# One weight tile per k for the latent and decay columns, in matmuls of 336 columns

## The chip, the cores and the metric

One Trainium2 chip, all 8 of its cores. Cores 0 to 3 work on one request group, cores 4 to 7 on the other; each core computes 128 of the 512 output rows of its group from the whole x of the group, and no core talks to another. The metric is device microseconds of the slowest core.

## The reference, cut to what matters

```python
h = rmsnorm(x, norm_mix_pre)
z = h @ w_in                     # 1024 rows of weights
cq, ckv, kr, hq, hff, hfb, hi, hg = split(z)   # 256, 128, 32, then five of 512 columns
a = rmsnorm(mla(cq, ckv, kr, ...))             # attention with latent keys and values
r = hgrn2(hq, hff, hfb, hi, hg, lbs, ...)      # f = lb + (1 - lb) * sigmoid(hff), recurrence in both directions
x = x + rmsnorm(concat(a, r) @ w_o)
x = x + rmsnorm(square(relu(rmsnorm(x) @ w_up)) @ w_down)
gate = sigmoid(x @ w_ple_gate)
x = x + rmsnorm((p @ w_ple) * gate)
```

`lbs` is a softmax over one entry, summed and reduced by its first, so it comes from a small tensor of 2 x 512. Everything is 32-bit float. D_MODEL is 1024, the feed-forward width 4096, the per-layer width 256.

## The kernel before

**Splitting.** Each product is made of three passes on TensorE: both operands are split into a high and a low part, and high x high, high x low and low x high are added in PSUM. ScalarE makes the high part of each weight tile (`high`, a rounding copy, L592), VectorE the low part (`low`, the rest, L845). Weights stream from DRAM into a ring of 7 raw slots of 1024 columns; SP issues the loads in the order of `TILES` and waits, per slot, for the low part of the tile that was there. Four pairs of high and low buffers (`PAIRS`) hold split tiles; ScalarE may fill one when TensorE has used the tile four places earlier.

**Order.** `schedule()` returns one list of steps, written out by hand; each engine runs through it and does its own part of each step. So the place of a step in the list sets its place in the queue of every engine that takes part in it.

**The front.** x is held transposed, 8 blocks k of 128 rows by 512 tokens. The step `xs` converts one block: ScalarE scales it and makes the high part `hh` (L614), VectorE the low part `hl` (L872). For each k TensorE then multiplies it with the latent columns (`lat`: 160 columns for each of the four chunks of 128 tokens, and 256 more, of cq, for chunk 0 alone) into banks 0 to 3, and with the `f` columns (512, for chunks 0 to 2) into banks 4 to 6. A `lat` tile and an `f` tile hold two k each and alternate in the stream; the first two tiles are loaded and split in halves, the first `lat` half from SP's queue, the first `f` half from ScalarE's. For k = 0, `first_rows` runs pass by pass over the four chunks (L1138). TensorE's first work are 22 matmuls of zeros (`WARMING`, L1292).

**Bounds.** The step `bounds` turns the small bounds tensor into its softmax: a subtraction on VectorE, Exp on ScalarE, a reciprocal, a product and a subtraction on VectorE. GpSimd then stores it and loads it back spread over all partitions; `spread` and the decays (`decay`) need it much later. It stands second in the list, and VectorE's subtraction, which waits for the tensor's load, ahead of the whole list.

**Squares.** `x_sq` squares a block of x on ScalarE (L617) and adds it on VectorE (L880). `x_sum` has TensorE add over partitions (L1300), in the list between the groups of k = 4, 5 and of k = 6, 7; `x_root` gives the row factors, on GpSimd. With them `lat_read` reads the latent rows, `sig` makes the sigmoid of the decays, `lat_turn` transposes the latent rows (the transposes of the rotary key columns are L1309).

**The end.** The gate product has two column halves of 512, four tiles each, in banks 2 and 3. Sigmoid, product with e, square and gain follow in `GATE_PIECES` of 512, 256 and 256 columns; GpSimd adds the three sums and takes the power (`root_of_parts`, L517 and L519), then VectorE makes y in two halves.

## Time and profile before

| | us |
|---|---|
| median of 3 runs | 272.17 (271.57 to 273.63) |
| profiled execution, its own time | 275.37 |
| its span, slowest core (core 4) | 273.5 |
| spans of the cores | 267.3 to 273.5 |
| TensorE busy | 258.6 |
| VectorE busy | 212.3 |
| ScalarE busy | 187.3 |
| DMA | 65.60 MB, mean 240 GB/s |

The span runs from the first to the last instruction of a core; the profiled execution's own time is 1.9 us more than its longest span. It is one execution, and 3.2 us above the median of the others. Busy times are those of core 4. The end of a matmul is modelled in the profile; for the cost of one in a row of them, the distance from start to start is read.

### The profile page before, as it was taken

The numbers are of one execution on the slowest core, as the hardware profiler recorded it, in microseconds if no ns is written. First come the engines' busy times: TensorE is split into PE (matmuls) and PEld (weight loads), VectorE is DVE, ScalarE is ACT, GpSimd is POOL, SyncE is SP. The second block draws the span as 40 slices with busy tenths as digits, with TensorE's granted clock in tenths as the row PEclk, the third lists the DMA queues.
The fourth block names the chain that finished last, engine by engine and source line by source line (L and its number), as shares of the span: only waits on it lengthen the run. The fifth ranks groups of instructions, "written<-read, shape, count | busy, mean of one in ns | idle before, by whom it ended". The sixth has DMA issues, their size and how long they took to land. (4 is left out here: it accounts for less than half of the span.)

```text
span 273.5 us, 3603 instructions; the slowest of 8 cores (267.3 to 273.5 us)
## 1 busy us (share of the span) xinstructions
PE 258.6 (95%) x1240; PEld 206.5 (75%) x1240; DVE 212.3 (78%) x271; ACT 187.3 (68%) x283; POOL 36.2 (13%) x47
## 2 busy tenths in 40 slices
PE   7889789999999999999999999999999999999990
PEld 6768688866577688889887768888888887888760
DVE  0665942789999956564799997989898989887963
ACT  2574924979489643452778898897889778774861
POOL 1100057201016000000030013030303000001002
PEclk9999959999999999999999999999999999999997
DMA  6999998598478306656259949999999999997002
GB/s 144 284 294 257 331 300 262 166 265 312 152 257 244 149 0 188 217 233 231 78 169 282 385 96 300 325 314 352 326 337 345 324 266 343 338 339 311 1 1 77
DMA packets 20050, 65.60 MB, mean 240 GB/s; under 512 B 2368, under 2 KB 3264, under 8 KB 20032
## 3 DMA queue, kind: packets, MB, share of 16 engines
q1 hardware_dynamic: 18272, 61.43, 68.9%
q10 hardware_dynamic: 1440, 3.28, 4.0%
q0 software_dynamic: 320, 0.66, 1.4%
q8 instruction: 10, 0.16, 0.3%
q14 instruction: 8, 0.07, 0.1%
HBM read 64.31 MB, written 0.53 MB: 237 GB/s over the span
## 5 line engine op out<-in xcount | busy, mean ns | idle before, releaser
L845 DVE TENSOR_TENSOR low<-raw,high 128x1024 fp32r<-128x1024 f32 (+2 forms) x110 | 132.1, 1229 | 23.8 <-ACT high L592 23.7
L592 ACT ACTIVATE high<-raw 128x1024 fp32r<-128x1024 f32 (+2 forms) x110 | 112.5, 1048 | 28.5 <-PE ps L1130 22.1
L1126 PE MATMUL ps<-high,hh 128*128 128x512 f32 (+2 forms) x116 | 49.4, 426 | 1.5 <-DVE low L845 1.5
L1128 PE MATMUL ps<-low,hh 128*128 128x512 f32 (+2 forms) x116 | 43.9, 379 | 0.0
L1130 PE MATMUL ps<-high,hl 128*128 128x512 f32 (+2 forms) x116 | 43.8, 378 | 0.0
L1126 PEld LDWEIGHTS ps<-high,hh 128*128 128x128 f32 x116 | 22.8, 196 | 8.1 <-DVE low L845 4.0
L1128 PEld LDWEIGHTS ps<-low,hh 128*128 128x128 f32 x116 | 22.8, 197 | 4.3 <-issue 1.4
L1130 PEld LDWEIGHTS ps<-high,hl 128*128 128x128 f32 x116 | 22.6, 195 | 4.1
L1130 PE MATMUL ps<-high,u_low 128*128 128x512 f32 x64 | 25.5, 398 | 0.0
L1126 PE MATMUL ps<-high,u_high 128*128 128x512 f32 x64 | 25.3, 396 | 0.0
L1128 PE MATMUL ps<-low,u_high 128*128 128x512 f32 x64 | 25.2, 394 | 0.0
L1126 PE MATMUL ps<-high,b_high 128*128 128x512 f32 x64 | 20.9, 407 | 0.5 <-DVE low L845 0.5
L1128 PE MATMUL ps<-low,b_high 128*128 128x512 f32 x64 | 20.2, 396 | 0.0
L1130 PE MATMUL ps<-high,b_low 128*128 128x512 f32 x64 | 20.1, 395 | 0.0
L1128 PEld LDWEIGHTS ps<-low,u_high 128*128 128x128 f32 x64 | 12.0, 188 | 3.0
L1130 PEld LDWEIGHTS ps<-high,b_low 128*128 128x128 f32 x64 | 12.0, 188 | 2.9
L1128 PEld LDWEIGHTS ps<-low,b_high 128*128 128x128 f32 x64 | 12.0, 188 | 2.9
L1130 PEld LDWEIGHTS ps<-high,u_low 128*128 128x128 f32 x64 | 12.0, 188 | 2.8
L1126 PEld LDWEIGHTS ps<-high,u_high 128*128 128x128 f32 x64 | 12.0, 188 | 2.8
L1126 PEld LDWEIGHTS ps<-high,b_high 128*128 128x128 f32 x64 | 11.3, 188 | 3.6 <-DVE low L845 1.3
L581 POOL TENSOR_TENSOR u_row<-rl 128x512 f32<-128x512 f32 x8 | 8.7, 1108 | 34.0 <-ACT rl L813 34.0
L688 ACT ACTIVATE prob<-ps,neg_max 128x512 f32<-128x512 f32 x8 | 5.5, 687 | 9.0 <-DVE neg_max L950 8.9
(218 smaller groups left out, 400.7 us busy)
## 6 DMA issues: line engine op xcount, KB each, us to landing
raw<-in_w_stream SPq DMA_DIRECT2D x105, 512.0 KB, 9.4
xt<-in_x_t SPq DMA_DIRECT2D x7, 256.0 KB, 11.3
gains<-in_gain_rows ACTq DMA_DIRECT2D x3, 512.0 KB, 5.9
raw<-in_w_stream SPq DMA_DIRECT2D x3, 416.0 KB, 12.3
w_q<-in_w_uq SPq DMA_DIRECT2D x1, 768.0 KB, 12.5
lb<-lb_kept POOLq DMA_DIRECT2D x1, 512.0 KB, 10.5
w_kv<-in_w_ukv SPq DMA_DIRECT2D x1, 512.0 KB, 13.7
k_t<-kr_t ACTq DMA_DIRECT2D x1, 512.0 KB, 8.8
```

The costliest lines, as they stand in the source:

```text
L581: pool.tensor_tensor(u_row[:, c % 2, :], rl[:, c % 2, :], rl[:, c % 2, :], ALU.mult).then_inc(u_made, 1)
L592: act.activation(high[n % PAIRS][:, cols], raw[slot][:, cols], ACT.Copy).then_inc(high_made, 1)
L688: act.activation(prob[:, h % 2, :], ps[:, h % 2, :], ACT.Exp, bias=small["neg_max"][:, h:h + 1], accum_out=small["p_sum"][:, h:h + 1]).the ...
L845: dve.tensor_tensor(low[n % PAIRS][:, cols], raw[raw_slot(n)[0]][:, cols], high[n % PAIRS][:, cols].bitcast(F32), ALU.subtract).then_inc(l ...
L1126: pe.matmul(out, act_high, w_high[:, cols], start=start, stop=False)
L1128: pe.matmul(out, act_high, w_low[:, cols], start=False, stop=False)
L1130: last = pe.matmul(out, act_low, w_high[:, cols], start=False, stop=stop)
```

## The change

- `lat` and `f` are loaded as one tile `both` per k, with f in columns 0 to 511 and the latent columns behind it, 928 in all, by two loads from SP. The stream in DRAM stays as it was, so each load takes half of a row block. Only k = 0 is split in two halves, the latent one first.
- `both_rows`: per k, first chunk 0 (416 latent columns), chunk 3 (160) and for chunks 1 and 2 one matmul of 336, the last 176 columns of f and the 160 latent ones, into banks 1 and 2; then f of chunk 0 (512) and the first 336 columns of f for chunks 1 and 2. For k = 0 `first_rows` stays as it is, and the 176 columns of f for chunks 1 and 2 come as matmuls of their own. `lat_done` is signalled after the first group of k = 7.
- The latent rows of chunks 1 and 2 are read from column 176 of their banks; `sig` of chunks 1 and 2 becomes two activations; the turned query goes to bank 3, and the waits for banks change with it.
- `xs.0` comes first, then the two halves; `bounds` comes after `xs.1` and the first square. The load of the bounds tensor is issued from ScalarE's queue after its first Exp; the first f half from SP's.
- The squares are spread between the tiles; `x_sum` stands between the two groups of k = 6. `WARMING` is 18.
- `value.1.7` comes ahead of `p_turn.0`, `value.2.0` ahead of `p_turn.1`.
- The second half of the gate product is made in two groups of 256 columns, in banks 3 and 6. The sums of the three pieces are added by VectorE (`gate_sum`).

```diff
-WARMING = 22
+WARMING = 18
...
+GATE_BANKS = (2, 3, 6)
...
+COUNT["both"] = KD
+KINDS = ["both", "g", "h", "q", "hg", "v", "wo", "ple", "up", "down", "gate"]
+TILES = [(k, j) for k in KINDS for j in range(COUNT[k])]
...
+OWN_LAT = LAT + Q_LORA
+BOTH = OWN_LAT + BANK
+SIDE = (LAT + BANK) // 2
+LAT_AT = (0, SIDE - LAT, SIDE - LAT, 0)
+SIG_DONE = {0: 1, 1: 3, 2: 5, 4: 6, 3: 7}
...
-    value.1.5 value.1.6 p_turn.0 log.1 p_copy.0 first.0 value.1.7 p_turn.1 first.1 value_read.1 mix_keys.1
-    p_copy.1 value.2.0 value.2.1 pv.0 score.2 k_sum max.2 exp.2 value.2.2 pv.1 score.3 level.0 max.3 exp.3
+    value.1.5 value.1.6 value.1.7 p_turn.0 log.1 p_copy.0 first.0 value.2.0 p_turn.1 first.1 value_read.1
+    mix_keys.1 p_copy.1 value.2.1 pv.0 score.2 k_sum max.2 exp.2 value.2.2 pv.1 score.3 level.0 max.3 exp.3
...
-    def both(j):
-
-        for i in range(2):
-            s.extend([("use", 2 * j, (None, i)), ("use", 2 * j + 1, (None, i))])
-
-    s += [("half", 0), ("bounds",), ("xs", 0), ("half", 1)]
-    split(0)
-    s.append(("xs", 1))
+    def both(*ks):
+
+        for k in ks:
+            s.extend([("use", k, (None, 0)), ("use", k, (None, 1))])
+
+    s += [("xs", 0), ("half", 0), ("half", 1), ("xs", 1), ("x_sq", 0), ("bounds",)]
     split(1)
     both(0)
     s.append(("xs", 2))
     split(2)
-    s.append(("xs", 3))
+    both(1)
+    s += [("xs", 3), ("x_sq", 1)]
     split(3)
-    both(1)
-    s += [("xs", 4), ("x_sq", 0)]
+    both(2)
+    s += [("xs", 4), ("x_sq", 2)]
     split(4)
-    s += [("xs", 5), ("x_sq", 1)]
+    both(3)
+    s += [("xs", 5), ("x_sq", 3), ("x_sq", 4)]
     split(5)
-    s += [("xs", 6), ("x_sq", 2)]
+    both(4)
+    s += [("xs", 6), ("x_sq", 5)]
     split(6)
-    s += [("xs", 7), ("x_sq", 3), ("x_sq", 4)]
+    both(5)
+    s += [("xs", 7), ("x_sq", 6)]
     split(7)
-    s += [("x_sq", 5), ("x_sq", 6), ("x_sq", 7)]
-    both(2)
-    s.append(("x_sum",))
+    s += [("x_sq", 7), ("use", 6, (None, 0)), ("x_sum",), ("use", 6, (None, 1))]
+    both(7)
     split(8)
     s.append(("x_root",))
     split(9)
-    s.append(("spread",))
-    s.append(("sig_table",))
-    both(3)
+    s += [("spread",), ("sig_table",)]
...
-    s += [(kind, i) for kind in ("gate_sig", "gate_mul", "gate_sq", "gate_gain") for i in (1, 2)]
-    s += [("gate_root",), ("y", 0), ("y", 1)]
+    s += [("gate_sig", 1), ("gate_sig", 2), ("gate_mul", 1), ("gate_mul", 2), ("gate_sq", 1), ("gate_sq", 2), ("gate_sum", 1)]
+    s += [("gate_gain", 1), ("gate_sum", 2), ("gate_root",), ("gate_gain", 2), ("y", 0), ("y", 1)]
...
-                cols = slice(tile_width(kind) // 2 if n < HALVED else 0, tile_width(kind))
-                sp.dma_start(raw[slot][:, cols], w_stream[STREAM_AT[kind] + j, :, cols]).then_inc(raw_loaded[slot], 16)
+                if kind == "both":
+                    done = half_loaded if n == 0 else (raw_loaded[slot], raw_loaded[slot])
+                    row, first = divmod(j, 2)
+                    lat = w_stream[STREAM_AT["lat"] + row, :, first * OWN_LAT:(first + 1) * OWN_LAT]
+                    f = w_stream[STREAM_AT["f"] + row, :, first * BANK:(first + 1) * BANK]
+                    sp.dma_start(raw[slot][:, BANK:BOTH], lat).then_inc(done[0], 16)
+                    sp.dma_start(raw[slot][:, 0:BANK], f).then_inc(done[1], 16)
...
             act.dma_start(xt[:, 0, :], x_t[0:P, :]).then_inc(x_loaded[0], 16)
-            act.dma_start(raw[1][:, 0:BANK], w_stream[STREAM_AT["f"], :, 0:BANK]).then_inc(half_loaded[1], 16)
-            act.dma_start(lb_small[:, :], hg_lb.rearrange("d (a b) -> (d a) b", b=64)).then_inc(lb_loaded, 16)
             act.wait_ge(filled, 3)
             act.activation(one_col[:, :], minus_half[:, 0:1], ACT.Exp)
+            act.dma_start(lb_small[:, :], hg_lb.rearrange("d (a b) -> (d a) b", b=64)).then_inc(lb_loaded, 16)
...
+                    if u in (1, 2):
+                        act.activation(decay[:, u, SIDE:BANK], ps[:, u, 0:SIDE - LAT], ACT.Sigmoid,
+                                       scale=rstd_x[:, t:t + 1]).then_inc(sig_made, 1)
+                        act.activation(decay[:, u, 0:SIDE], ps[:, DECAY_BANK[u], 0:SIDE], ACT.Sigmoid,
+                                       scale=rstd_x[:, t:t + 1]).then_inc(sig_made, 1)
+                    else:
...
-            dve.wait_ge(lb_loaded, 16)
-            dve.tensor_tensor(lb_small[:, :], lb_small[:, :], lb_small[:, :], ALU.subtract).then_inc(lb_step, 1)
...
+                elif kind == "gate_sum":
+                    i, = args
+                    total = small["ssq_n"][:, 4:5]
+                    dve.wait_ge(gate_squared, i + 1)
+                    if i > 1:
+                        dve.wait_ge(n_eps, 2)
+                    dve.tensor_scalar(total, total, small["ssq_n"][:, 4 + i:5 + i], EPS if i == 1 else 0.0, ALU.add,
+                                      ALU.add).then_inc(n_eps, 1)
...
+            def both_rows(k, part, wh, wl):
+
+                if k == 0 and part == 0:
+                    return first_rows(wh, wl)
+                if part == 0:
+                    pe.wait_ge(x_low_made, k + 1)
+                    groups = [(0, 0, BANK, OWN_LAT), (3, 3, BANK, LAT), (1, 1, SIDE, SIDE), (2, 2, SIDE, SIDE)]
+                else:
+                    groups = [(0, 4, 0, BANK), (1, 5, 0, SIDE), (2, 6, 0, SIDE)]
+                    if k == 0:
+                        groups += [(t, t, SIDE, SIDE - LAT) for t in (1, 2)]
+                for t, bank, first, n in groups:
+                    rows = slice(t * P, (t + 1) * P)
+                    last = passes([(ps[:, bank, 0:n], slice(first, first + n))], hh[:, k, rows], hl[:, k, rows], wh, wl,
+                                  k == 0 and first != SIDE, k == KD - 1)
+                if part == 0 and k == KD - 1:
+                    last.then_inc(lat_done, 1)
+                return last
...
+                    if c == 0:
+                        last = by_columns(ps[:, GATE_BANKS[0], :], a_high, a_low, pair, KD // 2, wh, wl)
+                    else:
+                        width = BANK // 2
+                        for q in range(2):
+                            for i in range(2):
+                                k = 2 * pair + i
+                                first = i * BANK + q * width
+                                last = passes([(ps[:, GATE_BANKS[1 + q], 0:width], slice(first, first + width))],
+                                              a_high[:, k, :], a_low[:, k, :], wh, wl, k == 0, k == KD - 1)
+                            if q == 0 and pair == KD // 2 - 1:
+                                last.then_inc(gate_quarter, 1)
...
+                    pe.wait_ge(sig_made, SIG_DONE[1])
                     for t in range(CHUNKS):
                         last = pe.transpose(ps[0:ROPE, 1, t * P:(t + 1) * P], kr_a[:, t, :], ident)
                     last.then_inc(lat_turned, 1)
                     pe.wait_ge(lat_normed, CHUNKS + 1)
-                    turn(2, [cq[:, k * P:(k + 1) * P] for k in range(2)], lat_turned)
+                    turn(3, [cq[:, k * P:(k + 1) * P] for k in range(2)], lat_turned)
```

## Rows read from the trace of the kernel before

**Rows 1.** All cores: span and mean granted clock of TensorE.

```profile
core 4: 273.5 us, clock 0.982
...
core 6: 267.3 us, clock 0.992
```

**Rows 2.** Line L1309, core 4, then core 6: durations ns, first and last start.

```profile
L1309 PEld LDWEIGHTS ps<-columns_sb,kr_a x4: 97/97/97, 53.9 to 54.2; 128*32 128x32 f32 x4
...
L1309 PEld LDWEIGHTS ps<-columns_sb,kr_a x4: 97/97/97, 47.9 to 48.2; 128*32 128x32 f32 x4
```

**Rows 3.** Timeline of TensorE, core 4: start, us, operation, idle before.

```profile
35.08 1.87 PE L1300 MATMUL ps<-mean_col,x_square 128*128 128x1 f32 x8 [2.51 <-DVE x_square L880]
...
36.81 0.69 PE L1126 MATMUL ps<-high,hh 128*128 128x416 f32 x1
...
41.94 0.40 PE L1130 MATMUL ps<-high,hl 128*128 128x512 f32 x1
...
42.17 0.40 PE L1126 MATMUL ps<-high,hh 128*128 128x512 f32 x1
...
44.41 0.43 PE L1126 MATMUL ps<-high,hh 128*128 128x512 f32 x1
```

**Rows 4.** Timelines of ScalarE, then VectorE, core 4, 12 to 35 us.

```profile
12.59 0.63 ACT L592 ACTIVATE high<-raw 128x512 fp32r<-128x512 f32 x1 [2.35 <-DMA raw<-in_w_stream]
...
30.14 1.04 ACT L592 ACTIVATE high<-raw 128x1024 fp32r<-128x1024 f32 x1
...
31.61 1.22 DVE L845 TENSOR_TENSOR low<-raw,high 128x1024 fp32r<-128x1024 f32 x1
...
32.75 2.28 DVE L880 TENSOR_TENSOR x_square<-x_square 128x512 f32<-128x512 f32 x3
```

**Rows 5.** Timeline of all engines, core 4, from the start.

```profile
1.38 6.63 PE L1292 MATMUL ps<-busy_work 128*128 128x512 f32 x22 [1.38 <-POOL busy_work L523]
...
5.60 0.55 ACT L607 ACTIVATE high<-raw 128x416 fp32r<-128x416 f32 x1 [1.98 <-DMA raw<-in_w_stream]
...
7.84 0.70 ACT L614 ACTIVATE hh<-xt,columns_sb 128x512 fp32r<-128x512 f32 x1
...
8.07 0.53 DVE L886 RECIPROCAL lb_inverse<-lb_small 16x64 f32<-16x64 f32 x1
...
8.69 0.73 PE L1138 MATMUL ps<-high,hh 128*128 128x416 f32 x4 [0.69 <-ACT hh L614]
...
10.42 0.50 PE L1126 MATMUL ps<-high,hh 128*128 128x512 f32 x1
```

**Rows 6.** Timeline of TensorE, core 4, full clock: latent group of k = 1.

```profile
12.81 0.35 PE L1128 MATMUL ps<-low,hh 128*128 128x416 f32 x1
...
13.00 0.35 PE L1130 MATMUL ps<-high,hl 128*128 128x416 f32 x1
...
13.60 0.28 PE L1128 MATMUL ps<-low,hh 128*128 128x160 f32 x1
...
13.71 0.28 PE L1130 MATMUL ps<-high,hl 128*128 128x160 f32 x1
```

**Rows 7.** Timeline of TensorE, core 1: first real matmul, first of k = 1.

```profile
10.62 0.72 PE L1138 MATMUL ps<-high,hh 128*128 128x416 f32 x4 [2.13 <-ACT hh L614]
...
16.06 0.35 PE L1126 MATMUL ps<-high,hh 128*128 128x416 f32 x1
```

**Rows 8.** DMA of core 4, 5 to 8 us, then 8 to 12.

```profile
DMA packets 253, 0.37 MB, mean 122 GB/s; under 512 B 59, under 2 KB 151, under 8 KB 253
...
DMA packets 524, 1.11 MB, mean 279 GB/s; under 512 B 56, under 2 KB 56, under 8 KB 524
```

**Rows 9.** Timeline of the tail, core 4: ScalarE's gate pieces, GpSimd's power.

```profile
266.14 0.66 ACT L829 ACTIVATE gate<-ps 128x256 f32<-128x256 f32 x2 [1.08 <-PE ps L1130]
...
268.69 0.56 POOL L519 TENSOR_TENSOR rstd_n<-ssq_n,minus_half 128x1 f32<-128x1 f32 x1
```

**Rows 10.** Timeline of TensorE, core 4: the first probability transposes.

```profile
89.71 0.66 PE L1247 MATMUL ps<-columns_sb,prob 128*128 128x128 f32 x4 [0.48 <-ACT prob L688]
```

More of the change, by code:

```diff
@@ L53 @@
 STREAM_AT = {k: sum(COUNT[j] for j in STREAM_KINDS[:n]) for n, k in enumerate(STREAM_KINDS)}
-KINDS = ["lat", "f", "g", "h", "q", "hg", "v", "wo", "ple", "up", "down", "gate"]
-TILES = [(k, j) for j in range(KD // 2) for k in ("lat", "f")] + [(k, j) for k in KINDS[2:] for j in range(COUNT[k])]
+COUNT["both"] = KD
+KINDS = ["both", "g", "h", "q", "hg", "v", "wo", "ple", "up", "down", "gate"]
+TILES = [(k, j) for k in KINDS for j in range(COUNT[k])]
 NT = len(TILES)
-FIRST = {k: TILES.index((k, 0)) for k in KINDS}
-END = {k: TILES.index((k, COUNT[k] - 1)) + 1 for k in KINDS}
-HALVED = 2
+FIRST = {k: sum(COUNT[j] for j in KINDS[:n]) for n, k in enumerate(KINDS)}
+END = {k: FIRST[k] + COUNT[k] for k in KINDS}
+OWN_LAT = LAT + Q_LORA
[3 more added lines that the diff above has]
+SIG_DONE = {0: 1, 1: 3, 2: 5, 4: 6, 3: 7}
 RAW = 7
@@ L85, in raw_slot, with loads_of @@
     return slot, max((m for m in range(n) if slot_of(m) == slot), default=None)
-RAW_USES = [sum(raw_slot(m)[0] == raw_slot(n)[0] for m in range(n + 1)) for n in range(NT)]
+def loads_of(n):
+    return 0 if n == 0 else 2 if n < KD else 1
+RAW_USES = [sum(loads_of(m) for m in range(n + 1) if slot_of(m) == slot_of(n)) for n in range(NT)]
 C_IDENT = 0
@@ L388, in trunk_kernel @@
         x_loaded = [sem(f"x_loaded{k}") for k in range(KD)]
-        half_loaded = [sem(f"half_loaded{n}") for n in range(HALVED)]
+        half_loaded = [sem(f"half_loaded{n}") for n in range(2)]
+        lat_done = sem("lat_done")
         half_high, half_low, turns_loaded = (sem(n) for n in ("half_high", "half_low", "turns_loaded"))
@@ L621, in act_program @@
                 elif kind == "lat_read":
-                    act.wait_ge(used, END["lat"])
+                    act.wait_ge(lat_done, 1)
                     act.wait_ge(x_rstd, 1)
@@ L827, in act_program @@
                     cols = GATE_PIECES[i]
-                    act.wait_ge(used, FIRST["gate"] + (4 if i == 0 else 8))
-                    act.activation(gate[:, cols], ps[:, 2:4, :].rearrange("p b c -> p (b c)")[:, cols],
+                    if i == 1:
+                        act.wait_ge(gate_quarter, 1)
+                    else:
+                        act.wait_ge(used, FIRST["gate"] + (4 if i == 0 else 8))
+                    act.activation(gate[:, cols], ps[:, GATE_BANKS[i], 0:cols.stop - cols.start],
                                    ACT.Sigmoid).then_inc(gate_act, 1)
@@ L1131, in passes, with first_rows @@
                 return last
[L1133 removed]
+            def first_rows(wh, wl):
                 def one_pass(rows_of, w, start):
                     for t in range(CHUNKS):
[L1137 to L1138 removed]
+                        n, to = OWN_LAT if t == 0 else LAT, LAT_AT[t]
+                        last = pe.matmul(ps[:, t, to:to + n], rows_of[:, 0, t * P:(t + 1) * P], w[:, BANK:BANK + n],
+                                         start=start, stop=False)
                     return last
```

72 lines of the change are left out of this document (33 added, 39 removed).

## The prediction

> **What bounds the kernel now.** I read the spans of all cores first, then the place of one fixed instruction on each core, then TensorE's timeline from the start to that instruction. The last core to finish is core 4 with 273.5 us, the first core 6 with 267.3 us [rows 1]. The transposes of the rotary key columns (L1309) start at 53.9 us on core 4 and at 47.9 us on core 6 [rows 2]. Span less that start is 219.6 and 219.4 us: all that separates the cores happens before this instruction, and it is the stage that the change rewrites. So I cost the front of the slowest core against a tail of 219.5 us.
>
> On core 4 the front loses time in three places. TensorE begins real work at 8.69 us; ScalarE has stood in the bounds step, waiting for its small tensor, from 6.15 us on and made the first rows of x only at 7.84 [rows 5]. At 35.08 us it has waited 2.51 us for VectorE's sum of squares, which `x_sum` needs [rows 3]. After that the granted clock is at its lower level, 1.2 GHz: between 36.81 and 41.94 us TensorE issues 17 matmuls, the 12 of the latent group of k = 6 and 5 of f. At the full clock their spacings are 0.19 us for 416 columns, 0.11 for 160 and 0.23 for 512 [rows 3, 6], so they would have taken 3 x 0.19 + 9 x 0.11 + 5 x 0.23 = 2.7 us in place of 5.1; 2.4 us are lost to the clock. On core 1 the same thing happens at the other end: 2.13 us idle before 10.62, and the first tile ends at 16.06 [rows 7], 5.4 us for what core 4 does in 12.6 - 8.7 = 3.9. That is 1.5 us lost.
>
> **The matmuls.** Column counts stay the same: per k and pass 416 + 3 x 160 + 3 x 512 before, 416 + 160 + 4 x 336 + 512 after, seven matmuls in both. A 160-column matmul costs 0.11 us, more than its columns in proportion to the 416 and 512 ones. For 336 no row exists; on the line through 416 and 512 it is 0.157 us, in proportion to 512 it is 0.151, and it can't cost more than 0.19, the 416-column spacing. I take 0.157. Before: 3 x (0.19 + 0.33 + 0.69) = 3.63 us per k. After: 3 x (0.19 + 0.11 + 0.63 + 0.23) = 3.47. Seven k save 1.1 us (bounds 1.2 below, and a loss of 1.7 were they all 0.19). k = 0 keeps its narrow latent pass and gains six matmuls of 176 columns: 3 x (0.23 + 0.31 + 0.22) = 2.3 against 2.1, 0.2 us more. Net 0.9 us.
>
> That the narrow ones cost 0.11 us agrees with the Trainium skill, "TensorE: Matmul & The Clock Gate", section "LDWEIGHTS (loading the stationary operand)": a load takes its columns over 1.2 GHz, 107 ns for 128 columns. By its section "Back-to-back issue gap" 336 columns would be 142 ns; the sum would gain another 1.2 us.
>
> **The start.** xt's first rows now come first on ScalarE, and the bounds step last. The first latent half is there at 5.60 us and split to 6.15 [rows 5]; the x conversion goes in ahead of it, in time in which ScalarE idled. The bound becomes the warm-up matmuls: 22 end at 8.0 us, 18 of them four spacings of 0.23 sooner, at 7.1. So TensorE starts at 7.1 in place of 8.69. Its narrow passes take 10.42 - 8.69 = 1.7 us [rows 5], the rest of k = 0 2.3: it wants the tile of k = 1 at 11.1. The first f half moves from ScalarE's queue into SP's, third there; if it comes late, TensorE waits at f of k = 0 in place of k = 1, which costs nothing more as long as k = 1 ends the wait.
>
> **The wait that is added.** Before, the latent half of k = 1 could be used before the f half; now one conversion covers both, so k = 1 begins only when the f half has landed. On core 4 ScalarE waited for it until 12.59 [rows 4]. A 1024-column tile takes 1.04 us on ScalarE and 1.22 on VectorE [rows 4]; at 928 columns, 0.95 + 1.11. k = 1 is ready at 14.65, 3.5 us after TensorE wants it. Behind that wait stands the whole of TensorE's queue. The bounds step, now between x of k = 1 and its tile, adds a reciprocal of 0.53 us [rows 5] and three operations of about 0.2 to VectorE; on core 4 they fit into the wait, on a core whose data are early they cost up to 1.2 us. I assume that an idle of 3.5 us brings the clock down once, as 2.51 and 2.13 did: 1.5 to 2.4 us by the two cases above, 2.1 taken, as this idle is the longest; 0 is the lower end.
>
> **The sum of squares.** It stood ahead of k = 6 and 7 (7.3 us of work); it now stands in the middle of k = 6. The tile of k = 7 was in by 30.14 [rows 4]. From there: conversion 0.95, square 0.6, low part and one add on VectorE 1.1 + 0.7, so about 33. The three adds that ran in a row from 32.75 to 35.03 [rows 4] are now spread between tiles. TensorE comes to `x_sum` at 14.65 + 2.1 + 5 x 3.47 + 1.8 = 35.9. The wait is covered by 2.9 us, and the second clock loss goes. Were the cover gone, it would cost 1 to 3 us and the clock loss again. The eight column sums took 1.7 us at the low clock, 0.9 at the full.
>
> **Front of core 4, added up:** 14.65 + 2.1 (clock) + 7 x 3.47 + 0.9 = 41.95 for the end of both groups. Before, it was 44.41 + 9 x 0.23 = 46.5 [rows 3]. What follows to L1309 stays 7.4 us (53.9 - 46.5): the latent reads start at `lat_done`, 1.6 us ahead of the end of f; the split `sig.1` costs one more short activation, and the transposes of bank 1 wait for it, which I leave at nothing; where it isn't hidden it costs that activation, about 0.4 us. L1309 is at 49.3, 4.6 us earlier.
>
> **The middle.** `value.1.7` goes ahead of the first probability transpose, where TensorE idled 0.48 us [rows 10]: 0.25 us, between 0 and 0.5. The banks moved for the turned query and q wait for events that are long past; nothing. SP issues 24 loads in place of 17 up to k = 7, all far ahead of their landing; their shorter rows are a rival below.
>
> **The tail.** The gate's last 512 columns become two groups of 256 with 24 more matmuls; on the same line 256 columns are 0.116 us, so 48 x 0.116 = 5.6 us against 24 x 0.23: nothing, at worst 48 x 0.04 = 1.9 us were they as dear as 336. The first group ends 6 matmuls, 0.7 us, ahead of the last. ScalarE's two gate pieces ran one behind the other from 266.14, and the power on GpSimd began at 268.69 [rows 9]; with one piece out of the way and the sums on VectorE I take 0.7 us off those 2.55, bounds 0 and 1.2.
>
> **The sum.** 4.6 + 0.25 + 0.7 = 5.5 us off the profiled execution's 275.37 (span 273.5 and 1.9 around it): 269.8. The median of the runs is 272.17, 3.2 lower. Its slowest core has less of the late data; half of that, 1.6 us, should stay a gain, since late data still set k = 1 but no longer hit the sum of squares. Forecast 268.2 us, own range 266.3 to 269.9.
>
> **Rivals.** (a) The wait at k = 1 is short and brings no clock loss: 2.1 off, 266.0. For it: the profiled execution is 3.2 us above the median, so its data came late even for this kernel. Chance 0.2. (b) Two waits, at f of k = 0 and at k = 1, with a second loss to the clock of 1.5 to 2.4 us and some waiting, 2.6 us more: 270.8. For it: from 5 to 8 us the queues bring only 122 GB/s [rows 8]. Chance 0.17. (c) The order does not do what it says, and TensorE still stands at `x_sum`: 2.5 + 1 us back, 271.7. Against it stand the 2.9 us of cover. Chance 0.03. (d) Slower: rows of 1664 and 2048 bytes replace those of 3328 and 4096, and the loads slow down. If the 122 GB/s of 5 to 8 us came of short rows, the 5.8 MB up to k = 7 would take some 47 us; the front turns slower than before when k = 7 lands after 53.9 - 7.4 - 3.5 - 2.1 = 40.9 us, which is below 157 GB/s. At 150 it lands at 42.7 and L1309 comes at 55.7, 1.8 us later than before; less nothing but the tail's 0.7 and the middle's 0.25 that is 0.9 over the profiled execution, and as no core escapes it, some 2 us over the median: 274. It decides from the first load on. Against it: from 8 to 12 us the rows are as short and bring 279 GB/s [rows 8]. Chance 0.05.
>
> On (d) the Trainium skill speaks against the change: "DMA: Bandwidth & Descriptors", section "Measured (HBM→SBUF, 128 partitions, SWDGE, issued from GpSimd)", wants at least 1 MiB per transfer for 75% of peak. With the 2.0 us that the page counts for each, paid one after another, seven more loads would be 14 us, an estimate from that page alone; the queues of this kernel hold many loads at once.
>
> **How the numbers follow.** Forecast 0.55. About 1% (2.7 us) is what a measurement here can tell from no change. Below 269.5: most of the forecast, (a), a little of (b): 0.73; within 1% 0.20; slower 0.07. The range takes in (a) and (b) to its value: 265.6 to 270.8.
>
> **What would show it.** L1309 of the slowest core at 47 to 50 us; span less L1309 about 218.4; TensorE's first real matmul near 7.1 to 8.2; an idle before k = 1 on most cores and none at `x_sum`; 336-column spacing 0.15 to 0.16. Wrong if the 336 spacing is near 0.19, if `x_sum` still waits, or if several fronts end after 50 us.

## The result, and the profile after

| | before | after |
|---|---|---|
| runs | 5 | 5 |
| median, us | 272.17 | 288.73 |
| from, to | 271.57, 273.67 | 287.42, 300.71 |
| ratio | | 1.0562 [1.0516, 1.0607] |
| profiled execution: time, span of core 4 | 275.37, 273.5 | 288.24, 286.2 |

The change made the kernel 16.6 us slower where 4.0 us less were forecast. Every core of the profiled execution is late, and the granted clock, at 0.98 to 0.995 before, is at 0.88 to 0.89 on all of them. Two of the cores, span and mean clock:

```profile
core 4: 286.2 us, clock 0.880
...
core 7: 283.1 us, clock 0.890
```

The clock by stretches, core 4 after. The columns are the stretch, then the busy time of TensorE, its weight loads, VectorE, ScalarE and GpSimd, and then PEclk, the granted clock, DMA share and GB/s:

```profile
40.00:46.00 6.00, 4.62 (x20) 3.38 (x18) 1.33 (x2) 3.54 (x8) 5.66 (x6) 1.00 1.01 327
46.00:50.00 4.00, 2.30 (x11) 2.07 (x12) 2.59 (x7) 1.74 (x2) 0.65 (x1) 0.63 1.00 322
...
54.00:58.00 4.00, 4.00 (x13) 2.35 (x12) 2.74 (x5) 2.23 (x4) 0.00 (x0) 0.89 1.02 214
58.00:100.00 42.00, 42.00 (x172) 31.47 (x171) 35.24 (x48) 28.07 (x42) 7.02 (x7) 0.81 0.55 177
100.00:200.00 100.00, 99.46 (x467) 84.03 (x467) 72.80 (x99) 61.53 (x102) 10.18 (x13) 0.81 0.69 220
...
220.00:224.00 4.00, 4.00 (x21) 3.28 (x20) 3.41 (x3) 3.29 (x5) 1.15 (x2) 0.99 1.04 330
224.00:260.00 36.00, 36.00 (x158) 29.01 (x157) 32.69 (x30) 28.07 (x29) 0.00 (x0) 1.00 0.99 321
```

From some 56 to some 220 us the clock is at 0.81, a value between 1.00 (2.4 GHz) and 0.50 (1.2 GHz), and then 1.00 again. The kernel before was at 1.00 all this time. The start of the rotary transposes (L1309 before, L1368 now), core 4 and core 0 after, to be read against [rows 2]:

```profile
L1368 PEld LDWEIGHTS ps<-columns_sb,kr_a x4: 150/150/150, 48.4 to 49.0; 128*32 128x32 f32 x4
...
L1368 PEld LDWEIGHTS ps<-columns_sb,kr_a x4: 97/97/97, 47.4 to 47.7; 128*32 128x32 f32 x4
```

Core 4 comes there at 48.4 us, 5.5 us sooner than before and 0.9 sooner than forecast; the eight cores come at 45 to 48.5. Span less that start is 237.8 us on core 4 against 219.5 before. **The front won what was forecast; 17 us and more were lost behind it, at the lower clock.** The price shows in one kind of row, three passes of 512 columns at about 101 us, core 4 before and then after:

```profile
100.91 0.39 PE L1128 MATMUL ps<-low,hh 128*128 128x512 f32 x1
101.14 0.39 PE L1130 MATMUL ps<-high,hl 128*128 128x512 f32 x1
```

```profile
100.75 0.43 PE L1163 MATMUL ps<-low,hh 128*128 128x512 f32 x1
101.02 0.43 PE L1165 MATMUL ps<-high,hl 128*128 128x512 f32 x1
```

A spacing of 0.23 us has become 0.27. TensorE is busy nearly throughout, so the longer spacing goes straight into the span.

Now the front itself. TensorE, core 4 after, from the first real matmul to the second tile (start, us, operation, idle before it and who ended it), and its sums of squares:

```profile
7.75 0.65 PE L1173 MATMUL ps<-high,hh 128*128 128x416 f32 x4
...
10.02 0.32 PE L1161 MATMUL ps<-high,hh 128*128 128x336 f32 x1
10.18 0.32 PE L1163 MATMUL ps<-low,hh 128*128 128x336 f32 x1
...
12.30 0.45 PE L1161 MATMUL ps<-high,hh 128*128 128x416 f32 x1 [0.56 <-DVE low L872]
...
31.34 0.32 PE L1165 MATMUL ps<-high,hl 128*128 128x336 f32 x1
31.49 0.95 PE L1358 MATMUL ps<-mean_col,x_square 128*128 128x1 f32 x8
```

The first real matmul is at 7.75 (8.69 in [rows 5]), 336 columns are spaced 0.15 to 0.16, the wait ahead of k = 1 is 0.56 us, and there is no idle at `x_sum`, where [rows 3] had 2.51. But one idle is new, behind the projection groups, core 4 and core 1 after:

```profile
47.70 1.09 PE L1305 MATMUL ps<-columns_sb,ckv_n 128*128 128x128 f32 x4 [3.08 <-DVE ckv_n L928]
...
47.28 0.63 PE L1305 MATMUL ps<-columns_sb,ckv_n 128*128 128x128 f32 x4 [1.70 <-DVE ckv_n L928]
```

And the queue that makes it, GpSimd, core 4 after:

```profile
33.52 2.02 POOL L565 TENSOR_TENSOR rstd_x<-ssq_x,minus_half 128x4 f32<-128x4 f32 x1 [13.45 <-DVE ssq_x L908]
35.55 1.04 POOL L552 TENSOR_SCALAR lb_rest<-lb 128x1024 f32<-128x1024 f32 x1
36.59 2.54 POOL L553 TENSOR_SCALAR lb<-lb,columns_sb 128x512 f32<-128x512 f32 x1
...
44.36 0.66 POOL L559 DMA_DIRECT2D tri<-in_masks  x1
45.10 0.25 POOL L522 TENSOR_SCALAR ssq_lat<-ssq_lat 128x5 f32<-128x5 f32 x1
45.44 1.21 POOL L524 TENSOR_TENSOR rstd_lat<-ssq_lat,minus_half 128x5 f32<-128x5 f32 x1
```

`lat_root` (45.10, 45.44) stands behind the whole of `spread` (35.55 to 44.36) in GpSimd's order. With both groups finished together and earlier, its sum is ready before `spread` is through; VectorE's `ckv_n` waits for the root, and the transposes of the latent for `ckv_n`. On core 4 this idle of 3.1 us is also followed by a clock of 0.63 over the next 4 us.

In what follows the executions of one kernel are of two kinds: in some no pair of cores (0 and 1, 2 and 3, 4 and 5, 6 and 7) has both its cores below a mean clock of 0.95, in others one or more pairs have, and ratios on the kernel before are those of the undisturbed executions wherever there were any.

### The profile page after: what moved, and what is told of

The parts are those of the page before. It is cut to its first block, busy times and chain, and to the rows that moved or that the text cites. A ratio compares the mean times of both kernels' runs of the same rounds, so it can differ in the third digit from the quotient of the medians.

```text
span 286.2 us, 3662 instructions; the slowest of 8 cores (283.0 to 286.2 us)
## 1 busy us (share of the span) xinstructions
PE 274.3 (96%) x1266; PEld 226.5 (79%) x1266; DVE 215.3 (75%) x272; ACT 189.5 (66%) x284; POOL 37.7 (13%) x45
## 4 chain that ended last, share of the span: by engine, by line
PE 73%; issue 11%; POOL 5%; DMA 5%; DVE 3%; ACT 1%; DVEq 0%; SPq 0%; POOLq 0%
PE ps L1161 18%; PE ps L1165 17%; PE ps L1163 17%; PE ps L1305 4%; PE ps L1407 3%; PE ps L1417 3%; PE ps L1451 3%; DMA lb_kept<-lb_small 3%; DMA xt<-in_x_t 2%; PE ps L1393 1%; PE ps L1391 1%; DVE low L872 1%; PE ps L1433 1%; PE ps L1344 1%; PE ps L1387 1%
## 5 line engine op out<-in xcount | busy, mean ns | idle before, releaser
L872 DVE TENSOR_TENSOR low<-raw,high 128x1024 fp32r<-128x1024 f32 (+1 forms) x109 | 133.3, 1247 | 21.9 <-ACT high L611 21.2
L611 ACT ACTIVATE high<-raw 128x1024 fp32r<-128x1024 f32 (+1 forms) x109 | 113.3, 1055 | 27.0 <-PE ps L1165 16.7
L1161 PE MATMUL ps<-high,hh 128*128 128x512 f32 (+4 forms) x118 | 51.7, 438 | 0.6 <-DVE low L872 0.6
L1163 PE MATMUL ps<-low,hh 128*128 128x512 f32 (+4 forms) x118 | 44.9, 380 | 0.0
L1165 PE MATMUL ps<-high,hl 128*128 128x512 f32 (+4 forms) x118 | 44.7, 379 | 0.0
L1161 PE MATMUL ps<-high,b_high 128*128 128x512 f32 x64 | 23.1, 445 | 0.5 <-DVE b_low L1112 0.4
L1163 PE MATMUL ps<-low,b_high 128*128 128x512 f32 x64 | 22.3, 433 | 0.0
L1165 PE MATMUL ps<-high,b_low 128*128 128x512 f32 x64 | 22.3, 433 | 0.0
L1165 PEld LDWEIGHTS ps<-high,b_low 128*128 128x128 f32 x64 | 14.0, 219 | 2.8
L1161 PEld LDWEIGHTS ps<-high,b_high 128*128 128x128 f32 x64 | 13.3, 219 | 3.4 <-issue 0.7
L977 DVE TENSOR_REDUCE neg_max<-ps 128x1 f32<-128x512 f32 x8 | 5.5, 688 | 13.1 <-PE ps L1407 13.1
```

Source lines behind the costliest of these rows:

```text
L611: act.activation(high[n % PAIRS][:, cols], raw[slot][:, cols], ACT.Copy).then_inc(high_made, 1)
L872: dve.tensor_tensor(low[n % PAIRS][:, cols], raw[raw_slot(n)[0]][:, cols], high[n % PAIRS][:, cols].bitcast(F32), ALU.subtract).then_inc(l ...
L977: dve.tensor_reduce(small["neg_max"][:, h:h + 1], ps[:, h % 2, :], AX.X, ALU.max, negate=True).then_inc(max_made, 1)
L1161: pe.matmul(out, act_high, w_high[:, cols], start=start, stop=False)
L1163: pe.matmul(out, act_high, w_low[:, cols], start=False, stop=False)
L1165: last = pe.matmul(out, act_low, w_high[:, cols], start=False, stop=stop)
```

## Experiments

Five sets of runs, on four chips (the expectations say "call" for a set); the kernel before ran beside each. "Low" counts executions in which at least one pair was low, and then the pairs; "rest" is the median of the other executions, the ratio that of the comparison with the kernel before. Only one execution of each run has a trace; that a low pair of the others had the 0.81 stretch is read from its mean clock and its span.

| set | kernel | low | pairs | rest, us | ratio |
|---|---|---|---|---|---|
| result | before | 0 of 5 | 0 of 20 | 272.17 | |
| | changed | 5 of 5 | 17 of 20 | none | 1.0562 |
| 1 | before | 1 of 13 | 2 of 52 | 274.0 | |
| | old tail, old middle | 3 of 11 | 3 of 44 | 272.9 | 0.9993 [0.996, 1.0025] |
| | spread late | 3 of 6 | 4 of 24 | 270.85 | 0.9899 [0.9853, 0.9946] |
| | 336 split | 4 of 5 | 6 of 20 | 277.5 | |
| | before, sum late | 1 of 4 | 2 of 16 | 276.7 | 1.0125 [1.0069, 1.018] |
| 2 | before | 2 of 11 | 3 of 44 | 272.4 | |
| | changed | 8 of 8 | 23 of 32 | none | 1.0556 [1.0488, 1.0624] |
| | long spread | 6 of 6 | 24 of 24 | none | 1.1106 [1.1059, 1.1152] |
| | 22 warm-ups | 6 of 6 | 22 of 24 | none | 1.0601 [1.0548, 1.0653] |
| | spread late, 22 warm-ups | 2 of 7 | 3 of 28 | 269.8 | 0.9886 [0.9836, 0.9936] |
| 3 | before | 2 of 35 | 4 of 140 | 274.15 | |
| | changed | 6 of 14 | 7 of 56 | 272.2 | 0.9953 [0.9917, 0.9988] |
| | old tail, old middle | 5 of 12 | 8 of 48 | 273.7 | 0.9993 [0.9959, 1.0026] |
| | old middle | 5 of 13 | 5 of 52 | 272.6 | 0.9949 [0.9911, 0.9987] |
| | spread late, pause | 7 of 13 | 8 of 52 | 275.2 | 1.0064 [1.0018, 1.011] |
| 4 | before | 0 of 26 | 0 of 104 | 274.2 | |
| | changed | 2 of 9 | 2 of 36 | 272.3 | 0.9932 [0.9901, 0.9962] |
| | spread late | 2 of 6 | 3 of 24 | 271.2 | 0.9895 [0.9856, 0.9933] |
| | spread late, pause | 6 of 13 | 7 of 52 | 274.5 | 1.0005 [0.9968, 1.0041] |
| | spread first | 1 of 12 | 2 of 48 | 272.0 | 0.9908 [0.9875, 0.9941] |
| 5 | before | 0 of 23 | 0 of 92 | 273.3 | |
| | changed | 7 of 14 | 9 of 56 | 271.3 | 0.993 [0.9898, 0.9961] |
| | spread first | 2 of 12 | 2 of 48 | 271.0 | 0.9934 [0.9898, 0.997] |

Sets 3 and 4 fell on the same chip; sets 1, 2 and 5 on one each, the three of them different.

**Tail and middle undone in the changed kernel.**

```diff
-    s += [("gate_sig", 1), ("gate_sig", 2), ... ("gate_gain", 1), ("gate_sum", 2), ("gate_root",), ("gate_gain", 2), ...]
+    s += [(kind, i) for kind in ("gate_sig", "gate_mul", "gate_sq", "gate_gain") for i in (1, 2)]
+    s += [("gate_root",), ("y", 0), ("y", 1)]
```

with the gate's one bank of 512 and the old line of MIDDLE. Expected: 

> The changed kernel with its gate tail and the order of value.1.7 and the first probability transposes as they were before; the front stays changed. In the changed kernel all eight cores have a granted clock of 0.81 from about 57 us to about 219 us of their span. Theory A: the denser front brings this clock about. Then it stays at 0.81 over 160 us here too, and the time is about 289 us (0.7 us more than the changed kernel for the old tail). Rival B: the new order in the middle or the tail brings it about. Then the clock is 1.00 in the middle and the time is about 269 us.

It came out at the time of the kernel before, between the two times expected, with the stretch in 3 executions of 11; the changed kernel did not run on that chip. Tail or middle can't bring the stretch: on the changed kernel it begins at some 56 us, ahead of both. Set 3 ran it again beside the changed kernel, and beside the old middle alone:

> The changed kernel with the gate's end and the order of the middle of the kernel before, which gave 274 us with the 0.81 stretch in 3 of 11 executions on another chip, though its front, its GpSimd queue and its wait before the transposes are those of the changed kernel. Theory: how often the stretch comes depends on the front and on the chip; expected here 285 to 289 us, as often as in the changed kernel. Rival: the new middle or end brings it (both come after 57 us, where it begins, so by their instructions they can't): expected 272 to 274.

> The changed kernel with the order of the middle of the kernel before alone. Same as the changed kernel within 0.5 us under the theory (0.81 as often); 270 to 272 us if the order of the middle brought the 0.81 stretch.

On that chip all three have the stretch about equally often; the first expectation of both, some 287 us, fell with the chip. The new tail is worth 273.7 - 272.6 = 1.1 us, the new middle 0.4 by the medians and nothing by the ratios.

**The spread step behind lat_root.**

```diff
-    s += [("spread",), ("sig_table",)]
+    s += [("sig_table",)]
-  ... use.g0 lat_sq lat_root use.g1 ...
+  ... use.g0 lat_sq lat_root spread use.g1 ...
```

> The changed kernel with GpSimd's five operations on the bounds (the step spread) moved behind lat_root. In the changed kernel TensorE waits 0.6 to 3.1 us for the normed latent rows, because lat_root stands behind them on GpSimd. Theory A (dense front): that wait goes, L1368's transposes start near 45 us on the slowest core in place of 48.4, and the clock still falls to 0.81, perhaps a little sooner: 285 to 288 us. Rival C: the clock falls because all cores resume together after that common wait. Then without the wait it stays at 1.00 and the time is about 265 us.

Where no pair was low it was 1% under the kernel before, 270.85 us, which is neither of the two expected times; 3 of 6 executions had the stretch (284.9 to 285.7 us). In the trace L1368 starts at 45.6 to 49.9 us, not near 45 on the slowest core. Its trace shows a pair of cores beside an undisturbed one. The clock by stretches, core 0, then core 2, of the same execution:

```profile
10.00:16.00 6.00, 4.72 (x31) 4.37 (x30) 5.20 (x10) 4.47 (x8) 0.76 (x1) 1.00 1.01 289
18.00:174.00 156.00, 155.46 (x718) 128.40 (x717) 114.89 (x166) 97.07 (x171) 26.11 (x26) 0.81 0.72 209
180.00:240.00 60.00, 60.00 (x276) 48.58 (x275) 54.38 (x49) 49.79 (x58) 7.54 (x8) 1.00 1.00 326
```

```profile
18.00:174.00 156.00, 153.75 (x792) 122.64 (x792) 127.97 (x179) 109.02 (x186) 30.19 (x28) 1.00 0.77 238
```

The stretch here runs from 17 to 177 us, in the changed kernel from 56 to 220: in each traced case it lasts some 160 us wherever it begins, and then the clock is whole again though the work is as dense as before. It also begins here before any engine comes to the step that was moved: in this execution neither the place of `spread` nor a pause ahead of the transposes can have brought it. Spans were 282.9 and 282.7 for the pair and 265.6 to 269.5 for the rest.

**The 336 columns cut in 176 and 160.**

```diff
+                    cuts = [(0, n)] if first != SIDE or n != SIDE else [(0, SIDE - LAT), (SIDE - LAT, SIDE)]
+                    for lo, hi in cuts:
-                        last = passes([(ps[:, bank, 0:n], ...
+                        last = passes([(ps[:, bank, lo:hi], ...
```

> The changed kernel with every matmul of 336 columns over f and latent columns cut into 176 and 160 columns of the same banks. TensorE's front has three more short matmuls for each of two chunks per k, some 0.4 us per k more, and fewer columns per us. Theory A in its narrow form (the columns per us of the front decide): the clock stays at 1.00 and the time is 267 to 271 us. Theory A in its wide form (that no core stands still in the front decides): the clock falls to 0.81 again, 289 to 292 us.

Each half is spaced 0.11 us. For half of the groups that is 6 x (0.22 - 0.154) = 0.4 us more per k, 2.8 in seven; L1368 came at 49.6 to 55.5 us. The one undisturbed execution took 277.5 us, more than either 267 to 271 or what the splits explain; the four others 289.8 to 304.8, so neither form of the theory is told from the other. The forecast's price of narrow and 336-column matmuls stands.

**The sum of squares late in the kernel before.**

```diff
-    both(2)
-    s.append(("x_sum",))
+    s += [("use", 6, (None, 0)), ("use", 7, (None, 0)), ("x_sum",), ("use", 6, (None, 1)), ("use", 7, (None, 1))]
```

> The kernel before with one edit: x_sum stands between the two k of the last pair of tiles, in place of ahead of that pair, so that TensorE no longer stands idle ahead of it on cores 0, 3, 4 and 5. Theory A, wide form (no core stands still from the start on): the clock falls to 0.81 here as well, and the time is about 286 us. Rival: something else that the change does (start, one tile per k, 336 columns) is needed; then the clock stays at 1.00 and the time is 268 to 271 us.

Slower by 1.25%, at 276.7 us where no pair was low, which neither theory expected. The waits of TensorE, core 4, between 8 and 60 us:

```profile
PE ps L1246 <- DVE ckv_n L900: 3.4, 1, 3.4
```

The idle at the sum is gone and 3.4 us have come up at the transposes, on every core, by the same queue of GpSimd. That was the first clear sight of the failed step: what moves the end of the groups without moving `spread` turns into this wait. One of its four executions had two low pairs (mean clock 0.88, spans 289.5 to 290.9 us), a shape that none of the 113 executions of the kernel before has.

**The changed kernel, with a longer spread, with the old warm-up, and with the spread late.**

> The changed kernel, unaltered, next to the kernel before on the chip on which the others of this call run. Theory: the lower granted clock of 0.81 that lies over some 160 us of a pair of cores comes at random per execution and pair, and this kernel draws it far more often than the kernel before (17 of 20 pairs against 0 of 20 in the runs of the result). Expected: 0.81 in more than half of the executions, those near 287 us, the executions without it 269 to 272 us, and the kernel before with it in at most one execution in ten. Rival, it lay with the chip or the hour: both kernels draw it equally often.

> The changed kernel with the second operation of the spread step on GpSimd repeated eight times more (same values), so that lat_root behind it comes some 8 to 10 us later (an operation of 512 columns there took about 1.0 us). Two questions. If the wait of the transposes for ckv_n is GpSimd's queue, its 3.1 us become 10 to 13 us on all cores and the full-clock executions come out 8 to 11 us above the changed kernel's, near 280; if it is something else, nothing moves. And if the 0.81 stretch wants all cores to run without a pause until some 56 us, it is now rarer than in the changed kernel: under one execution in four. If it doesn't depend on that, it stays as often, and those executions lie near 297 us.

> The changed kernel with the 22 warm-up matmuls of the kernel before in place of 18. Forecast by steps: TensorE's first real matmul 0.9 us later, most of it given back in the wait at k = 1; so within 1 us of the changed kernel, in the full-clock executions as in those with 0.81. If the shorter warm-up were what brings the 0.81 stretch, it is now as rare as in the kernel before; the theory that the front as a whole brings it says as often as in the changed kernel.

> The changed kernel with the spread step on GpSimd behind lat_root (as in the earlier run) and 22 warm-up matmuls. Full-clock executions: 270.5 to 271.5 us, 1% below the kernel before, and 0.5 to 2 us below the changed kernel as long as GpSimd's queue is what the transposes wait for. The 0.81 stretch in about every second execution, as in the earlier run of the late spread, unless the warm-up brings it.

```diff
+                    for i in range(8):
+                        pool.tensor_scalar(lb[:, 2, :], lb[:, 0, :], col(C_SEL), None, ALU.mult).then_inc(pause, 1)
+                        pool.wait_ge(pause, i + 1)
```

is the longer spread; `WARMING = 22` the second. The theory held and its rival fell: on one chip, in one set, the kernel before had the stretch in 2 of 11 executions and the changed kernel in 8 of 8. Some cores of one of these eight, span and mean clock:

```profile
core 1: 283.4 us, clock 0.886
core 2: 268.5 us, clock 0.993
core 3: 266.1 us, clock 0.992
```

Cores 2 and 3 run the same program at the same time as the rest, whose spans are 281.7 to 285.7 us, and finish some 17 us sooner. The long spread made every pair low in every execution. The waits, core 4:

```profile
PE ps L1308 <- DVE ckv_n L931: 14.5, 1, 14.5
```

The idle went to 14.5 us and not the 10 to 13 expected (the operation takes more than 1.0 us in this place), and the clock fell to 0.50 from 49 to 63 us; the 0.81 stretch then began at 67 us. So a longer pause before the projections did not prevent it, as one question of this run had it; it came in all pairs every time. Its median of 302.84 us is 14.9 over the changed kernel's 287.95: L1368 comes at 59.3 to 62.5 us, some 13 later (45.3 to 49.3 in the changed kernel), and the way from there to the end is 2 us longer (238.3 for 236.3, medians of the cores). 22 warm-ups changed nothing (288.72 us, 22 of 24 pairs). The late spread took it from 23 of 32 pairs to 3 of 28, and this is the one edit that did so on a chip where it is common: 269.8 us against 287.95. Beside the kernel with 22 warm-ups it differs in the place of `spread` alone, so that place changes how often the stretch comes there; it was expected in every second execution.

**Pause or idle GpSimd?** The early spread differs from the late one in two things: TensorE pauses ahead of the projections, and GpSimd is idle beside them. Two kernels part them: one with the late spread and two operations of 512 columns put ahead of `lat_root`, one with the spread ahead of `x_root`, when GpSimd is free.

```diff
-    s += [("xs", 6), ("x_sq", 5)]
+    s += [("xs", 6), ("x_sq", 5), ("spread",)]
...
-    s += [("spread",), ("sig_table",)]
+    s += [("sig_table",)]
```

> The changed kernel once more, as the measure for the three others of this call on the same chip. So far it drew the 0.81 stretch in all 13 executions, in 2 to 4 of the 4 pairs of cores. Expected again: some 287 us. If this chip is one on which it is rare, the early-spread kernels all come out near 272 here.

> The late spread (which gave 270.1 us, the 0.81 stretch in 3 of 28 pairs of cores) with two operations of 512 columns put ahead of lat_root on GpSimd, so that the transposes of the latent wait 1.5 to 3 us as in the changed kernel, while the spread itself still runs beside the projections. If the pause before the projections brings the 0.81 stretch, it now comes in most executions: 285 to 289 us. If the place of the spread brings it (GpSimd idle while the projections run), it stays rare and the kernel gives 272 to 274 us, the pause alone.

> The changed kernel as the measure for this call's chip. On the chip of the result and on one other all of its 13 executions had the 0.81 stretch, on a third 6 of 14 had it. Expected: one of these two pictures, 287 or 272 us; the three others are read against it.

> The changed kernel with the spread step behind lat_root: no pause of the transposes, GpSimd busy beside the first 10 us of the projections. Expected on any chip 270 to 271.5 us, the 0.81 stretch in one pair of cores in ten or fewer.

> The late spread with two operations ahead of lat_root: pause of 3.2 us before the transposes, GpSimd busy beside the projections. If this chip draws the stretch with the changed kernel in most executions, this one tells the pause from the idle GpSimd: pause theory, as often as the changed kernel and 287 to 290 us; theory of the idle GpSimd, as rare as in the late spread and 275 us.

> The changed kernel with the spread step ahead of x_root on GpSimd, in the time after 20 us in which GpSimd idled: no pause of the transposes, and GpSimd idle beside the projections. By the waits alone it is 1 to 2 us faster than the changed kernel in full-clock executions, 270 to 271.5 us; VectorE's splits beside the spread could take some of that. Pause theory: the 0.81 stretch is rare on every chip. Theory of the idle GpSimd: as often as in the changed kernel.

> The changed kernel as the measure for this chip: near 287 us with the 0.81 stretch in nearly all executions on a chip like that of the result, near 272 us with it in every third execution or fewer on one like the last two calls'.

> The spread step ahead of x_root once more: no pause of TensorE before the projections, and GpSimd idle beside them. If this chip draws the stretch with the changed kernel in most executions: as often here would mean that the idle GpSimd goes with it, rarely that the pause does. If the chip draws it rarely, this run only measures the kernel: 270 to 272.5 us, 0.5 to 1% below the kernel before.

The waits of the kernel with spread first, core 0, and its GpSimd:

```profile
PE ps L1161 <- DVE low L872: 3.3, 3, 1.5
```

```profile
30.10 1.23 POOL L552 TENSOR_SCALAR lb_rest<-lb 128x1024 f32<-128x1024 f32 x1 [8.71 <-DMA lb<-lb_kept]
...
38.83 1.07 POOL L565 TENSOR_TENSOR rstd_x<-ssq_x,minus_half 128x4 f32<-128x4 f32 x1
44.21 0.26 POOL L522 TENSOR_SCALAR ssq_lat<-ssq_lat 128x5 f32<-128x5 f32 x1 [4.31 <-ACT front_junk L652]
```

No wait at L1305 is left. But these three sets fell on two chips on which the changed kernel has the stretch in 15 of 37 executions (18 of 148 pairs). Spread first, with neither pause nor busy GpSimd, has it in 3 of 24 (4 of 96 pairs); the late spread with a pause of 3.2 us and a busy GpSimd in 13 of 26 (15 of 104). Both point to the pause and against the idle GpSimd, by counts too small to show it: the late spread without a pause had it in 2 of 6 there. On the chips where it is nearly certain neither was run. The pause alone, at the full clock, costs 274.5 - 271.2 = 3.3 us beside the late spread in set 4, its own length. Where the pause was to bring 285 to 289 us in most executions, or the place of `spread` 272 to 274, the undisturbed time was 275.2 and about half were low: neither. Spread first was expected at 270 to 271.5 us in set 4 and came at 272.0.

## Why the prediction was wrong

**The step that failed: "What follows to L1309 stays 7.4 us", and the base under it, a tail of 219.5 us for every core.** Both took what lies behind the rewritten front as fixed. Shown by the runs: (1) TensorE pauses for GpSimd's queue ahead of the transposes, and (2) in every execution of the result, and in 28 of all 50 of the changed kernel, at least one pair loses 17 us or more to a granted clock of 0.81 in the tail. That core 4 still reached L1368 near the forecast time (48.4 for 49.3 us) is luck: it came to `x_sum` at 31.5 us in place of 35.9, 4.4 sooner, because neither the long wait nor the clock loss at k = 1 came, and 3.5 of that went into the way from there to L1368.

(2) decides the size: core 0 of the profiled execution needs 236.9 us from L1368 to the end, the cores of the same kernel in the undisturbed trace of set 3 need 218.9 to 221.2. Three of those cores, span and clock, and the place of L1368 on the first:

```profile
core 4: 266.1 us, clock 0.997
core 5: 271.5 us, clock 0.990
...
core 7: 271.4 us, clock 0.979
```

```profile
L1368 PEld LDWEIGHTS ps<-columns_sb,kr_a x4: 97/97/97, 46.7 to 47.0; 128*32 128x32 f32 x4
```

No rival of the prediction had this. The nearest, (d), asked what the front triggers on the queues, not what it does to the clock behind it. The kernel before did not show it in this shape at all. In 5 of its 113 executions pairs were low, but each time one pair at a mean clock of 0.81 to 0.85 and its neighbour at 0.875 to 0.95 (294.6 to 303.4 us). The kernels with the new front have such a shape about as often, in 7 of 166 executions (without the long spread), and beside it, in 67, only pairs at 0.88 to 0.90. It is the second shape that the change brings; the kernel before has it in 0 of 113. The Trainium skill would have given the rival: "TensorE: Matmul & The Clock Gate", section "Seeing it yourself", tells of a limiter that takes the clock to 13/16 within about 5 to 20 us of a third core of a die starting dense matmuls, and advises 1.95 GHz for such kernels. The size agrees, 0.81. The start agrees only if it is counted from the transposes (8 to 12 us behind them in the result's trace); TensorE is busy from 8 us on, and the stretch begins at 56 to 58. The scope and the duration differ here: it came by pairs of cores (2 and 3 spared while 0, 1, 4 to 7 were low), it ended after 160 us under unchanged work, and 108 of 113 executions of the kernel before ran all eight cores densely without it.

Why this kernel draws it so much more often is settled in part. On one chip the place of one step of GpSimd was enough, 22 of 24 pairs against 3 of 28 with the same warm-up. That it works through the pause is argued and not shown: the late spread, without the pause, still had low pairs in 7 of 19 executions on three chips, one of them from 17 us on, and the kernel before in 5 of 113. So something else in the new front raises the odds too, and which part of it stays open. What differs between the chips stays open.

**The full-clock value.** Where no pair is low, the changed kernel is at 0.993 to 0.995 of the kernel before, 2.0 us by the medians of each of sets 3, 4 and 5, not 4.0. The steps of the sum, by the undisturbed trace of set 3:

- Matmuls: forecast 0.157 us for 336 columns and 3.47 per k. Measured 0.154, and from k to k on core 1 after 20.26 - 16.82 = 3.44. Right; the other price named there, 0.142 us, is too low. Two rows of the 416-column matmul that begins a k:

```profile
16.82 0.35 PE L1161 MATMUL ps<-high,hh 128*128 128x416 f32 x1
...
20.26 0.35 PE L1161 MATMUL ps<-high,hh 128*128 128x416 f32 x1
```

- The start: forecast 7.1, measured 7.2 to 8.1 after and 6.9 to 8.5 in set 3, about as in the range that the prediction gave for it. 22 warm-ups gave 0.5 to 1 us later and the same time in the end.
- The added wait: forecast ready at 14.65, idle 3.5, clock loss 2.1. In the profiled execution of the result the idle was 0.4 to 2.1 us on all cores and no clock fell: rival (a). In set 3, cores 5 and 7 had 2.19 and 2.39 and fell to 0.50, while core 3 had 2.79 and stayed at 1.00. Cores 2, 3 and 7, the first matmul of k = 1 and the sums of squares:

```profile
12.79 0.46 PE L1161 MATMUL ps<-high,hh 128*128 128x416 f32 x1 [1.26 <-DVE low L872]
...
31.99 0.95 PE L1358 MATMUL ps<-mean_col,x_square 128*128 128x1 f32 x8
...
14.96 0.46 PE L1161 MATMUL ps<-high,hh 128*128 128x416 f32 x1 [2.79 <-DVE low L872]
...
34.16 0.95 PE L1358 MATMUL ps<-mean_col,x_square 128*128 128x1 f32 x8
...
14.89 0.72 PE L1161 MATMUL ps<-high,hh 128*128 128x416 f32 x1 [2.39 <-DVE low L872]
...
36.97 0.95 PE L1358 MATMUL ps<-mean_col,x_square 128*128 128x1 f32 x8
```

From k = 1 to the sum cores 2 and 3 take 19.2 us, core 7 22.1 and core 5 20.8: the clock loss is 2.9 and 1.6, where 2.1 was taken, and the length of the idle does not tell on which core it comes. Core 5 waited 1.74 more at f of k = 0, which is rival (b). So on some cores with late data the loss of [rows 3] is still there, at another place; both came to L1368 at 52.2 us, the others at 46.3 to 49.4, and the slowest core sets the time. The prediction's 49.3 for that core is 2.9 short.
- The sum of squares: no idle at `x_sum` on any core of the result. Right there, but the cover is not complete: in other executions with this front single cores waited 1.1 to 2.1 us for it, as in rival (c) (core 2 of the changed kernel in set 2: 1.13). Its place on the two slowest cores of set 3 was 37.0 and 37.5 us, 35.9 forecast.
- To L1309: the difference between `x_sum` and L1368 was forecast at 49.3 - 35.9 = 13.4 us. With the spread late and 22 warm-ups it is 13.4 to 13.5 on seven of eight cores; in the changed kernel 14.0 to 15.4, and 16.9 on core 4, where the pause and the clock behind it add up. The term was right but for GpSimd's queue, which takes 0.6 to 2.0 us, and 3.5 on core 4. (With the spread first it is 13.3 to 18.6: VectorE's splits then wait longer, 3.3 us in the row shown above.)
- The tail: 1.1 us, forecast 0.7, bounds 0 to 1.2. The gate's last piece and the power, core 4, set 3, against [rows 9]:

```profile
259.83 0.38 ACT L856 ACTIVATE gate<-ps 128x256 f32<-128x256 f32 x1 [0.33 <-PE ps L1165]
...
261.54 0.66 POOL L593 TENSOR_TENSOR rstd_n<-ssq_n,minus_half 128x1 f32<-128x1 f32 x1 [15.61 <-DVE ssq_n L1141]
```

1.71 us between them in place of 2.55. Yet span less L1368 is 219.4 (median of the eight), where 218.4 was forecast: with the old tail and middle it was 220.6 and not 219.5, so the new front gives 1.1 us back behind L1368. Small waits seen there are `v_att` 0.5 and, on core 2, `cq_t` 1.5 (why there is not shown).
- The middle: 0.25 forecast; the wait for `prob` of [rows 10] is replaced by one for `p_tr` of 0.8. Nothing gained.

Added up against the forecast: late cores keep a clock loss at k = 1, the pause costs 1.7, and 1.1 us come back behind L1368; these take more than the 2.0 us that are missing, and faster cores in the median execution make up for part of it. This last sum is argued, not shown.

**The version that beats both.** In undisturbed executions moving `spread` away from `lat_root` is enough: 269.8 us with the late spread and 22 warm-ups (0.9886 of the kernel before), 272.0 and 271.0 with the spread first (0.9908 and 0.9934), which on two chips has low pairs in 3 of 24 executions. Over all executions of set 5, low ones included, the median of the spread first is 271.76 us against 279.45 for the changed kernel and 273.29 before. The late spread is no such safe choice: over all of its six executions of set 1 its median is 278.24 us against 274.12 before.

## What to carry to other kernels

When a stage is shortened, follow each engine's queue behind it, the idle ones above all: a step that GpSimd did "in time it had" was in time only because TensorE was late. And a forecast for a kernel that keeps all cores' TensorE busy needs the granted clock as a term of its own: read it by stretches and by pairs of cores in several executions, since one profiled execution of the kernel before may show none of it.

## What the runs showed of the hardware

- A granted clock of 0.81 for about 160 us, by pairs of cores, beginning at 17, at 56 to 59 or at 67 to 70 us in different kernels. 512 columns go from 0.23 to 0.27 us. It cost 17 us of 270 (285 to 289 us, for one pair or four alike). A second shape, in the kernel before too, has no trace: one pair with a mean clock of 0.81 to 0.85 over the whole span beside a neighbour pair at 0.875 to 0.95; the kernel before took 294.6 to 303.4 us with it.
- How often the stretch came differed from chip to chip: with the same kernel 8 of 8 executions on one, 8 of 23 and 7 of 14 on two others.
- An idle of 2.19 or 2.39 us of TensorE at k = 1 was followed by the clock at 0.50 (cores 5 and 7 of set 3); one of 2.79 us on core 3 of the same execution was not.
